# Four places for split weights instead of five from the merge on, with two more raw places

## The diff under test

From unit 30 on, four pairs of split places are used in turn instead of five. The room of the fifth pair (160 to 175 KB) becomes the raw places 15 and 16, so from unit 27 on the raw places go round by nine instead of seven, and from unit 55 on by twelve instead of ten. These two can be loaded first when the stick-breaking part is through (`av_pe`), as its tiles lie there. In the orders of VectorE and ScalarE each split from unit 31 on (ScalarE: from 30 on) stands one place later, so that the pair it fills has been freed by then.

```diff
--- before.py
+++ after.py
@@ -56,10 +56,10 @@
 
 
 RAW_SLOT = ([0, 1, 10, 0] + [1, 11, 10, 0, 8, 9, 1, 11, 10, 0, 8, 6, 7, 1] + [10, 6, 0, 1, 14, 1, 0] + [1, 0]
-            + [(2, 3, 4, 5, 1, 10, 0)[(u - 27) % 7] for u in range(27, 55)]
-            + [(7, 12, 13, 2, 3, 4, 5, 1, 10, 0)[(u - 55) % 10] for u in range(55, UNITS)])
+            + [(2, 3, 4, 5, 1, 10, 0, 15, 16)[(u - 27) % 9] for u in range(27, 55)]
+            + [(7, 12, 13, 3, 4, 5, 1, 10, 0, 15, 16, 2)[(u - 55) % 12] for u in range(55, UNITS)])
 W_SLOT = ([0, 1, 0, 1] + [(2, 0, 1)[(u - 4) % 3] for u in range(U_QB, U_V)] + [1, 0, None, 1, 0, 1, 1, 4, 0, 1, 4, 0]
-          + [(2, 3, 1, 4, 0)[(u - 30) % 5] for u in range(30, UNITS)])
+          + [(2, 1, 4, 0)[(u - 30) % 4] for u in range(30, UNITS)])
 
 HI_BY = ["dve" if u in (1, 2, 3) else "act" for u in range(UNITS)]
 LO_BY = ["dve" for u in range(UNITS)]
@@ -102,7 +102,7 @@
 X_PART_OF = (0, 1, 2, 2, 3, 3, 4, 4)
 
 SEMS = """
-vec_in ident_in negm_in mask_in x0_in x1_in x2_in x3_in x4_in raw0_in raw1_in raw2_in raw3_in raw4_in raw5_in raw6_in raw7_in raw8_in raw9_in raw10_in raw11_in raw12_in raw13_in raw14_in first_in hi_first lo_first
+vec_in ident_in negm_in mask_in x0_in x1_in x2_in x3_in x4_in raw0_in raw1_in raw2_in raw3_in raw4_in raw5_in raw6_in raw7_in raw8_in raw9_in raw10_in raw11_in raw12_in raw13_in raw14_in raw15_in raw16_in first_in hi_first lo_first
 xown_in gfin_in
 hi_act hi_dve lo_dve linear_done half_done dve_chain act_chain ones_made
 lb_diff lb_exp x_hi x_lo x_sq_made x_sq norm0_pe r_ready rtok_ready
@@ -145,7 +145,7 @@
         X_hi, X_lo = at("X_hi", 0, [P, KT, T], F32R), at("X_lo", 32, [P, KT, T], F32R)
         vmem = at("vmem", 48, [P, 2, D])
         kmem = at("kmem", 56, [P, KT, M])
-        raw = [at(f"raw{i}", o, [P, 2048]) for i, o in enumerate((64, 72, 16, 24, 32, 40, 128, 136, 144, 152, 198, 176, 48, 56, 148))]
+        raw = [at(f"raw{i}", o, [P, 2048]) for i, o in enumerate((64, 72, 16, 24, 32, 40, 128, 136, 144, 152, 198, 176, 48, 56, 148, 160, 168))]
         W_hi = [at(f"W_hi{i}", o, [P, 2048], F32R) for i, o in enumerate((80, 88, 112, 160, 0))]
         W_lo = [at(f"W_lo{i}", o, [P, 2048], F32R) for i, o in enumerate((96, 104, 120, 168, 8))]
 
@@ -216,7 +216,7 @@
         def wide(b):
             return ps[:, b:b + 2, :].rearrange("p a b -> p (a b)")
 
-        raw_in = [sem[f"raw{i}_in"] for i in range(15)]
+        raw_in = [sem[f"raw{i}_in"] for i in range(17)]
         x_in = [sem[f"x{i}_in"] for i in range(5)]
 
         def raw_arrived(e, u):
@@ -239,7 +239,7 @@
             if u == 25:
 
                 e.wait_ge(sem["linear_done"], TICK["k3"])
-            if u in (30, 31):
+            if u == 30:
                 e.wait_ge(sem["av_pe"], SB_HEADS)
 
         def memory_key_place(j):
@@ -275,6 +275,9 @@
                 elif v is not None:
                     hi_made(sp, v)
                     lo_made(sp, v)
+                elif RAW_SLOT[u] >= 15:
+
+                    sp.wait_ge(sem["av_pe"], SB_HEADS)
                 elif RAW_SLOT[u] == 14:
 
                     sp.wait_ge(sem["pred_done"], LEVELS + 1)
@@ -1177,26 +1180,25 @@
             merge_a(0)
             turned_lo("ybT", ybT_lo, ybT_hi, 0)
             split_lo(30)
-            split_lo(31)
             merge_b(0)
             merge_a(1)
             turned_lo("mT", mT_lo, mT_hi, 0)
             merge_b(1)
+            split_lo(31)
             split_lo(32)
+            turned_lo("mT", mT_lo, mT_hi, 1)
             split_lo(33)
-            turned_lo("mT", mT_lo, mT_hi, 1)
             split_lo(34)
             split_lo(35)
             split_lo(36)
-            split_lo(37)
             dve.wait_ge(sem["xown_in"], 16)
             residual(U_OUT + 2, 0, "x1_made", 2)
-            split_lo(38)
+            split_lo(37)
             residual(U_OUT + 3, 1, "x1_made", 2)
             turned_lo("x1T", x1T_lo, x1T_hi, 0, V_XATTN)
             turned_lo("x1T", x1T_lo, x1T_hi, 1, V_XATTN)
             sum_of_squares(1)
-            split_lo(39)
+            split_lo(38)
 
             def queries(half):
                 cols = slice(half * HALF, (half + 1) * HALF)
@@ -1225,29 +1227,29 @@
                           oT_hi[:, cols].rearrange("p c q -> p (c q)")).then_inc(sem["oT_lo"], 1)
 
             queries(0)
+            split_lo(39)
             split_lo(40)
             split_lo(41)
-            split_lo(42)
             softmax_max(0)
             queries(1)
             softmax_scale(0)
+            split_lo(42)
+            softmax_max(1)
             split_lo(43)
-            softmax_max(1)
+            softmax_scale(1)
             split_lo(44)
-            softmax_scale(1)
+            cross_out_lo(0)
             split_lo(45)
-            cross_out_lo(0)
             split_lo(46)
             split_lo(47)
-            split_lo(48)
             cross_out_lo(1)
             residual(U_XO + 2, 0, "x2_made")
-            split_lo(49)
+            split_lo(48)
             turned_lo("x2T", x2T_lo, x2T_hi, 0, V_FFN)
             residual(U_XO + 3, 1, "x2_made")
             turned_lo("x2T", x2T_lo, x2T_hi, 1, V_FFN)
             sum_of_squares(2)
-            split_lo(50)
+            split_lo(49)
 
 
             def hidden(j):
@@ -1273,8 +1275,8 @@
                     hidden_lo(0 if step[2] else step[1] - 1)
                 elif step == ("out", FB - 1):
                     hidden_lo(FB - 1)
-                if u + 4 < UNITS:
-                    split_lo(u + 4)
+                if u + 3 < UNITS:
+                    split_lo(u + 3)
 
             dve.wait_ge(sem["half_done"], 1)
             dve.tensor_tensor(X[:, 0:HALF], X[:, 0:HALF], ps[:, 1, :], ALU.add).then_inc(sem["x3_made"], 1)
@@ -1536,7 +1538,6 @@
             split_hi(29)
             act.wait_ge(sem["av_pe"], SB_HEADS)
             f(ybtok[:], ps[:, 3, :]).then_inc(sem["yb_made"], 1)
-            split_hi(30)
 
 
             def turned_hi(name, hi, half, gain=None):
@@ -1565,25 +1566,25 @@
                 f(rn[:, n:n + 1], rn[:, n:n + 1], ACT.Exp, scale=-0.5).then_inc(sem["r_norm"], 1)
 
             turned_hi("ybT", ybT_hi, 0)
+            split_hi(30)
             split_hi(31)
+            turned_hi("mT", mT_hi, 0)
             split_hi(32)
-            turned_hi("mT", mT_hi, 0)
             split_hi(33)
+            turned_hi("mT", mT_hi, 1)
             split_hi(34)
-            turned_hi("mT", mT_hi, 1)
             split_hi(35)
             split_hi(36)
             split_hi(37)
             split_hi(38)
-            split_hi(39)
             squares("x1_made", 0, 1)
             turned_hi("x1T", x1T_hi, 0, V_XATTN)
             squares("x1_made", 1, 1)
             turned_hi("x1T", x1T_hi, 1, V_XATTN)
             norm(1)
+            split_hi(39)
             split_hi(40)
             split_hi(41)
-            split_hi(42)
 
             def turned_queries(p):
                 act.wait_ge(sem["qxT_pe"], p + 1)
@@ -1614,24 +1615,24 @@
 
             turned_queries(0)
             softmax_exp(0)
-            split_hi(43)
+            split_hi(42)
             turned_queries(1)
             turned_p(0)
-            split_hi(44)
+            split_hi(43)
             memory_values(0)
             softmax_exp(1)
-            split_hi(45)
+            split_hi(44)
             cross_out_hi(0)
             turned_p(1)
+            split_hi(45)
+            memory_values(1)
             split_hi(46)
-            memory_values(1)
             split_hi(47)
+            cross_out_hi(1)
             split_hi(48)
-            cross_out_hi(1)
             split_hi(49)
+            turned_hi("x2T", x2T_hi, 0, V_FFN)
             split_hi(50)
-            turned_hi("x2T", x2T_hi, 0, V_FFN)
-            split_hi(51)
             turned_hi("x2T", x2T_hi, 1, V_FFN)
             squares("x2_made", 0, 2)
             squares("x2_made", 1, 2)
@@ -1659,8 +1660,8 @@
                     hidden_hi(0 if step[2] else step[1] - 1)
                 elif step == ("out", FB - 1):
                     hidden_hi(FB - 1)
-                if u + 5 < UNITS:
-                    split_hi(u + 5)
+                if u + 4 < UNITS:
+                    split_hi(u + 4)
             act.preload_act_table_set(LOG_EXP)
             squares("x3_made", 0, 3)
             squares("x3_made", 1, 3)
```

## The computation

```python
def reference(x, mem, g_mix, w_in, ..., g_final):          # x 1 x 1024 x 1024, mem 1 x 256 x 1024, float32
    h = rms_norm(x, g_mix)
    q_a, f_a, i_a, o_a, q_b, k_b, v_b = jnp.split(h @ w_in, IN_OFFSETS, axis=-1)
    y_a = hgrn2_mixer(q_a, f_a, i_a, o_a, lb, g_hgrn)      # 4 heads of 128, gated recurrence
    y_b = stick_breaking_mixer(q_b, k_b, v_b)              # 8 heads of 64
    gate_a, gate_b = jnp.split(jax.nn.sigmoid(h @ w_gate), 2, axis=-1)
    merged = gate_a * (y_a @ w_proj_a) + gate_b * (y_b @ w_proj_b)
    x = x + merged @ w_out
    x = x + cross_attention(rms_norm(x, g_xattn), rms_norm(mem, g_mem), w_xq, w_xkv, w_xo)
    gate, up = jnp.split(rms_norm(x, g_ffn) @ w_ffn_in, 2, axis=-1)   # hidden width 2816
    x = x + (silu(gate) * up) @ w_ffn_out
    return rms_norm(x, g_final)
```

## The kernel as it stood

| | before |
|---|---|
| time, median of 3 runs | 511.64 us (511.56 to 511.82) |
| time of the profiled execution | 511.71 us |
| its span on the slowest core | 509.9 us (cores 506.3 to 509.9) |
| TensorE matmul busy | 486.2 us, 95% |
| VectorE busy | 342.5 us, 67% |
| ScalarE busy | 283.6 us, 56% |
| HBM read | 89.81 MB, 177 GB/s over the span |
| chain that ended last, by engine | PE 81%, DVE 9%, ACT 5%, issue 3% |

### Profiler output for the unedited kernel

The page is one execution under the profiler, slowest core; times in us unless marked ns, Lnnn a source line. Parts: engine busy times, 40 slices in busy tenths (PEclk is TensorE's granted clock), DMA queues, the critical chain, the costliest instruction groups (busy, mean ns, idle before and its releaser), DMA issues.

```text
span 509.9 us, 6031 instructions; the slowest of 8 cores (506.3 to 509.9 us)
## 1 busy us (share of the span) xinstructions
PE 486.2 (95%) x2368; PEld 408.3 (80%) x2368; DVE 342.5 (67%) x344; ACT 283.6 (56%) x319; POOL 0.2 (0%) x4
## 2 busy tenths in 40 slices
PE   1999999999999999999999999999999989999995
PEld 1787888888888888887898999677787768888884
DVE  2795982325886437376857695997655887787783
ACT  3845555244775223555524563778555986666653
POOL 0000000000000000000000000000000000000000
PEclk9989999999888999999999989989899978888999
DMA  8970620725974002220012499889966999999101
GB/s 211 339 228 18 166 82 16 233 84 174 299 216 136 0 1 83 84 82 0 13 72 82 131 320 343 280 263 339 316 192 197 299 339 341 345 341 352 57 1 42
DMA packets 13564, 90.72 MB, mean 178 GB/s; under 512 B 1632, under 2 KB 1888, under 8 KB 3040
## 3 DMA queue, kind: packets, MB, share of 16 engines
q1 hardware_dynamic: 12816, 88.63, 54.2%
q10 hardware_dynamic: 720, 1.70, 1.2%
HBM read 89.81 MB, written 0.52 MB: 177 GB/s over the span
## 4 chain that ended last, share of the span: by engine, by line
PE 81%; DVE 9%; ACT 5%; issue 3%; DMA 1%; SPq 0%; DVEq 0%; ACTq 0%
PE ps L344 47%; PE ps L331 16%; PE ps L788 6%; DVE W_lo L838 3%; PE ps L566 2%; ACT W_hi L1298 2%; DVE el L1084 1%; PE ps L459 1%; DMA x_raw<-x_t 1%; PE ps L488 1%; DVE Kb L841 1%; PE ps L555 1%; PE ps L357 1%; ACT Kb L1298 1%; PE ps L716 1%
## 5 line engine op out<-in xcount | busy, mean ns | idle before, releaser
L838 DVE TENSOR_TENSOR W_lo<-raw,W_hi 128x2048 fp32r<-128x2048 f32 x78 | 176.7, 2285 | 46.9 <-ACT W_hi L1298 46.0
L1298 ACT ACTIVATE W_hi<-raw 128x2048 fp32r<-128x2048 f32 (+1 forms) x77 | 144.6, 1891 | 62.7 <-PE ps L344 51.9
L344 PE MATMUL ps<-W_hi,X_hi 128*128 128x512 f32 x184 | 75.0, 408 | 0.0
L344 PE MATMUL ps<-W_hi,X_lo 128*128 128x512 f32 x184 | 73.4, 399 | 0.0
L344 PE MATMUL ps<-W_lo,X_hi 128*128 128x512 f32 x184 | 73.2, 398 | 0.0
L331 PE MATMUL ps<-X_hi,W_hi 128*128 128x512 f32 x128 | 42.1, 411 | 10.8 <-DVE W_lo L855 10.7
L344 PEld LDWEIGHTS ps<-W_hi,X_lo 128*128 128x128 f32 x184 | 35.7, 194 | 7.7
L344 PEld LDWEIGHTS ps<-W_lo,X_hi 128*128 128x128 f32 x184 | 35.7, 194 | 6.9
L344 PEld LDWEIGHTS ps<-W_hi,X_hi 128*128 128x128 f32 x184 | 35.8, 194 | 6.8
L331 PE MATMUL ps<-X_lo,W_hi 128*128 128x512 f32 x128 | 40.7, 400 | 0.0
L331 PE MATMUL ps<-X_hi,W_lo 128*128 128x512 f32 x128 | 40.6, 399 | 0.0
(11 more groups left out here) (229 smaller groups left out, 801.5 us busy)
## 6 DMA issues: line engine op xcount, KB each, us to landing
raw<-weights SPq DMA_DIRECT2D x79, 1024.0 KB, 10.2
x_raw<-x_t SPq DMA_DIRECT2D x3, 1024.0 KB, 14.1
x_raw<-x_t SPq DMA_DIRECT2D x2, 512.0 KB, 7.1
raw<-weights SPq DMA_DIRECT2D x1, 768.0 KB, 9.8
mask<-constants ACTq DMA_DIRECT2D x1, 512.0 KB, 5.8
X<-x_own ACTq DMA_DIRECT2D x1, 512.0 KB, 9.8
gfin<-g_final_rows ACTq DMA_DIRECT2D x1, 512.0 KB, 14.2
out_own<-X SPq DMA_DIRECT2D x2, 256.0 KB, 2.2
```

The costliest lines, as they stand in the source:

```text
L344: mm = pe.matmul(bank, a(kx + k), w, start=(first and k == 0 and n == 0), stop=(last and k == 3 and n == 2), skip_group_check=True)
L838: dve.tensor_tensor(W_lo[s][:], raw[RAW_SLOT[u]][:], W_hi[s][:].bitcast(F32), ALU.subtract).then_inc(sem["lo_dve"], 1)
L1298: return act.activation(dst, src, func, **kw)
```

## Expected

TensorE, busy for 95% of the span, was taken to set the time with its few waits; +2.0 us from the later turn, less 0.3 us for the clock, gave 513.3 us, range 511.9 to 514.8.

## On the chip

The kernel now needs 0.56% more time.

| | before | changed |
|---|---|---|
| time, median | 511.60 us (511.50 to 511.82, 4 runs) | 514.65 us (514.38 to 515.54, 4 runs) |
| ratio | | 1.0056, 95% interval 1.0042 to 1.0070 |
| profiled execution: time, span of the slowest core | 511.71, 509.9 us | 514.76, 513.0 us |
| spans of the 8 cores | 506.3 to 509.9 us | 508.7 to 513.0 us |
| mean granted clock, by core | 0.943 to 0.952 | 0.947 to 0.955 |

The changed kernel is 3.05 us slower. On the two other chips of the experiments one die ran at a lower clock than the other in many executions, so there a ratio is taken from the executions without that difference and several medians stand without an interval, and I compare stages core by core, on the faster die (cores 4 to 7) above all.

A forecast was written before the change was run, and what follows sets the result against it.

The forecast's parts named there:

- the late split: Merge: unit 31's low split follows the second merge product, ends near 331.2 us, and unit 31 starts 3.9 us later.
- The loss up to the first turn of x1: Merge to residual: units 31 to 34 and half a memory unit end near 346, 2.4 us later; second turn 2.0 later.
- the feed-forward part, taken as zero: Feed-forward part: splits are still several units ahead and TensorE doesn't wait for data, so zero change.
- slack ahead of the residual: Before the residual: TensorE waited until 343.54 us behind four splits of 2.22 us, so some of the 3.9 us is given back.
- From x1 to the feed-forward part: Behind the second turn of x1: the norm, ScalarE's splits and the softmax hang on it and shift with it.
- a clock that comes back after rest: Some stretches: a TensorE that rested was granted the full clock, taking 0.3 us off the loss.
- Fewer pairs, more raw places: Feed-forward part: the two added raw places feed a TensorE that doesn't wait for data, so zero.

## Afterwards

### Why the prediction was right, and where it was off

The forecast was 513.3 us (511.9 to 514.8), slower, for the reason that one weight split lands too late in the merge. The kernel took 514.65 us, 3.05 us more than before instead of 1.7, inside the range. The direction, the place and the late split held. The loss up to the first turn of x1 was about half its real size in the forecast, and the feed-forward part, taken as zero, was -2.3 us, so that two errors partly cancel: that the number lies in the range is in part luck.

Stages are counted on each core from ScalarE's first copy of the turned y_b (the output of the stick-breaking part), in the merge ahead of unit 30, to the first copy of the turned x1 (the residual behind `w_out`), to the first gate (`gt`) of the feed-forward part, and to the end.

**Main cause.** VectorE makes the low part of unit 31, the first of `w_out`, behind the second merge product instead of ahead of the first, and TensorE stands still for 3.98 us until it is there; then its granted clock falls to 0.50 of full speed (1.2 GHz). Up to the turned x1 this costs 3.8 to 5.5 us over the eight cores. With only these orders changed, and five pairs and 15 raw places as before, a kernel took 518.06 us where the one before took 514.11 (ratio 1.0091, 1.0065 to 1.0116). With only these orders put back in the changed kernel, the wait was gone and the turned x1 came 24.3 to 24.9 us behind the turned y_b instead of 29.1 to 30.7. With nothing but the low split of unit 31 moved up again, ahead of the low parts of the merged half, it came 25.5 to 26.1 us behind; the kernel before has 25.2 to 25.3.

**The late split.** It was said that unit 31 would start 3.9 us later, since its split would end 2.24 us behind the second merge product, and that moving it out of the way would bring that product nothing, since the high part of unit 30 comes later too. Counted from the turned y_b on core 6, unit 31 starts at 12.48 us (332.54 - 320.06) instead of 8.39 (327.30 - 318.91), so 4.1 us later. The wait of 1.35 us of VectorE for the high part of unit 30 is in the trace. That step was right.

**What reaches the first turn of x1.** It was said that slack ahead of the residual takes some back, so that the turn would be 2.4 us later, and the next one 2.0. The first copy of the turned x1 is 4.4 us later on core 6 (29.66 against 25.24 us), 3.8 to 5.5 over the cores. This is the term that was mis-sized: the units between were counted near full speed (14.6 us with turns, from the start of unit 31 to the turn), and took 16.9 (332.54 to 349.42). The slack was read too large as well. The turn that TensorE was said to have waited for until 343.54 us shows a wait of 0.21 us, in the kernel before:

```profile
343.54 0.75 PE L665 MATMUL ps<-ident,X 128*128 128x128 f32 x4 [0.21 <-DVE X L1171]
```

The units took 16.2 us there (327.30 to 343.54), and 15.1 in the changed kernel with its wait filled, so that some 1.2 us came back and not 1.5. The standstill itself brought the fall of the clock: in every one of the 24 core records of the kernels with the 4.0 us wait (three profiles of eight cores) the clock went to 0.50 behind it, and in none of the 40 in which the wait was absent or filled did it do so in the merge. With the wait filled by 15 matmuls that nobody reads, and the split as late as ever, the turned x1 came 28.0 to 28.3 us behind the turned y_b: 2.8 to 3.1 us over before is the wait, near the 2.4 of the forecast, and another 1.2 to 2.2 us, against the changed kernel on cores 4 to 7 of the same chip, is the clock. The Trainium skill, "TensorE: Matmul & The Clock Gate", Part 1 on the clock gate, says that an idle TensorE is gated down to 1.2 GHz and gets 2.4 GHz back after sustained work. The trace agrees, with 0.50 behind the 3.98 us wait and 1.00 again from 338 to 342 us.

**From x1 to the feed-forward part.** It was said that everything behind that turn shifts with it. It does: 4.2 us later at the turned queries (42.87 against 38.64 us, core 6) and 4.0 us at the first gate.

**The feed-forward part, taken as zero.** It is 2.3 us shorter in the changed kernel, gate to end (median 96.2 against 98.5 us over the cores). Here are the stretches around the first gate, core 6, of the kernel before

```profile
408.00:412.00 4.00, 2.19 (x9) 1.46 (x7) 2.49 (x2) 3.97 (x5) 0.00 (x0) 0.82 1.02 311
412.00:416.00 4.00, 3.66 (x11) 2.94 (x12) 4.00 (x5) 3.60 (x4) 0.00 (x0) 0.58 1.00 369
```

and of the changed one, where the same work lies some 5 us later

```profile
416.00:420.00 4.00, 2.51 (x12) 2.14 (x12) 3.03 (x4) 3.90 (x6) 0.00 (x0) 0.84 1.04 350
420.00:424.00 4.00, 4.00 (x21) 3.24 (x20) 4.00 (x5) 3.57 (x3) 0.00 (x0) 1.00 0.99 328
```

Before, one wait of 1.7 to 2.2 us for the first hidden product was followed by some microseconds at a clock of 0.50 on five of eight cores and at 0.81 on a sixth. In the changed kernel the low part of unit 49 comes one place later, TensorE waits 0.6 us for it and then only 1.5 us for the product, and from 4 to 8 us behind the first gate the clock is at 1.00 on all eight. What is shown is that gate to end goes with the clock: its mean from the first gate on is 0.858 to 0.880 before and 0.885 to 0.896 in the changed kernel. In the kernel before with only these low splits later the stretch took 95.7 to 96.0 us on the die with a mean of 0.892 to 0.906 and 98.4 to 99.2 on the die with 0.857 to 0.864, and the whole time didn't move measurably (ratio 0.9992, 0.9979 to 1.0005). On the faster die of that chip it was the order and not the lateness: a kernel with the merge orders changed alone, which gets there some 4 us late with the old order of these splits, took 97.3 to 97.8 us for the stretch. Whether that holds on the first chip, and why the slower die gained nothing, stays open. The forecast had 0.3 us for a clock that comes back after rest; the clock did more than that both ways, taking 1 to 2 us in the merge and giving most of the 2.3 at the end, of which about 0.5 is the shorter wait for the product.

**What is left of the 3.05 us.** From the turned y_b to the end the slowest core took 1.9 us more (192.90 against 191.01), and the median core 2.2. The other 1.15 us of the slowest core was there ahead of the first changed order, and no run shows where it comes from. So the 1.7 us of the forecast stands near a net that was reached by other terms, 4.1 us lost up to the first gate and 2.3 given back.

**Fewer pairs, more raw places.** They were taken as zero, and they show no cost: with the merge orders put back, four pairs and 17 raw places leave no new wait on TensorE from 315 to 420 us, and the time was 513.08 us beside 514.11, without an interval.

### What to carry to other kernels

When an order is shifted by one place for the sake of a buffer, look at each place for the consumer that starts next: most of the shifts were free, and one, ahead of a unit that TensorE was about to start, was worth more than the whole result. A standstill of TensorE of some microseconds can cost more than itself (4.0 us cost another 1.2 to 2.2 here), so price it with some of the matmuls behind it at half speed. Moving the one late split up left 0.76 and 0.32 us of the 4.0; if a standstill can't be removed, filling it with matmuls that nobody reads is worth a try. And read the name of a releaser with care: the 3.98 us wait was put down to ScalarE, which had finished 8 us earlier, and the split that TensorE waited for was VectorE's.

### What the runs showed of the hardware

- Useless work can pay: with 15 matmuls in the wait the changed kernel took 514.08 us instead of 516.34 (medians without an interval; on cores 4 to 7 the part from the turned y_b to the end took 188.5 to 188.7 us instead of 189.8 to 190.8), and the granted clock did not go to 0.50 behind it on any of the eight cores.
- The granted clock has a third level of 0.81. In the kernel before on the first chip it holds from 428 to 472 us on all eight cores, with TensorE and the DMA engines both busy, and from 480 to 500 us, when the last load has landed, it is 1.00 on all eight with TensorE just as busy. On the second chip the mean of that last stretch was 0.87 to 1.00, and the 0.81 came back there with next to no load, so that it doesn't need the loads. A row of the kernel before on the first chip, and one of the changed kernel with the merge orders of before on the second (both core 0; the last two columns are the DMA share and GB/s):

```profile
484.00:488.00 4.00, 4.00 (x19) 3.29 (x19) 3.01 (x4) 2.71 (x3) 0.00 (x0) 1.00 0.00 0
...
486.00:490.00 4.00, 4.00 (x17) 3.34 (x16) 2.52 (x3) 2.64 (x3) 0.00 (x0) 0.81 0.02 4
```

  The Trainium skill, "TensorE: Matmul & The Clock Gate", Part 1 on the clock gate, has a limit of 13/16 for a whole die once three of its cores run dense matmuls, held while the load lasts. The 0.81 agrees, but on the first chip it ended while the matmuls of all eight cores went on, and the measurement decides.
- A wait of 4.0 us was followed by a clock of 0.50 on 24 of 24 core records, one of 1.6 us or less, in the merge or at the first gate, on none. Between them it isn't fixed: the wait of 1.7 to 2.2 us in the kernel before was followed by it on five of eight cores, one of 2.2 to 2.4 us on four cores of the kernel with the merge orders changed alone by a clock of 0.81.
